# Reordering the start of a two-layer hybrid trunk, and a place of their own for the SSM's in-chunk matrices

### Which function is being tuned?

```python
h = rms_norm(x, norm1)
z = h @ w_in                      # u_a (SSM), v_b (conv), u_c (pool), gates
y_a = s5_mixer(u_a, ...) @ ssm_w_proj
y_b = conv_module(v_b, ...)
y_c = pool_mixer(u_c, ...)
merged = gates[:, :, 0] * y_a + gates[:, :, 1] * y_b + gates[:, :, 2] * y_c
x = x + merged @ w_out
h = rms_norm(x, norm2)
x = x + (jax.nn.silu(h @ w_gate) * (h @ w_up)) @ w_down
# s5_mixer: per group 64 complex states, h_t = Abar h_{t-1} + Bbar u_t,
# y = Re(C h) + D u, then gelu and a gated product
```

### Which lines change?

- Layer 0: the squares of the first block come ahead of all sines; their last three tiles move from ScalarE to VectorE. The norm of each block is put one block further ahead of the projection that reads it; the projections of layer 0 wait for each tile of `apply` and not for all eight. Most constants come after the norms.
- The rows of `u` of block 3 in layer 0 are issued on two queues (SyncE and ScalarE), and ahead of the tables.
- `km` gets a place of its own, and `km_in` is issued earlier in both layers. `cv1`, `wpr` and four `gt` tiles change places for it; the first copy of conv block 1 now waits until rows of two staging tiles have left.
- The first weight slots wait for other pieces of x.

```diff
-            step(g0, 6)
-            step(ra)
             squares(0)
-            step(g0, 2)
             finish(0)
             squares(1)
-            step(g0, 2)
             finish(1)
-            drain(block("u", l, 0))
             squares(2)
-            step(g0, 2)
+            ub = block("u", l, 0)
+            step(ub, 2)
+            finish(2)
+            step(ub, 2)
+            squares(3)
+            step(g0, 3)
             ub = block("u", l, 1)
             step(ub, 2)
-            finish(2)
-            drain(ub)
-            squares(3)
-            step(g0, 2)
+            finish(3)
+            step(g0, 5)
+            step(ub, 2)
+            put("pt_in", l)
             ub = block("u", l, 2)
             step(ub, 2)
-            finish(3)
-            put("pt_in", l)
-            step(ra)
-            drain(ub)
-            step(ra)
             step(g0, 2)
+            step(ra, 3)
+            step(ub, 2)
+            step(g0, 3)
+            ub = block("u", l, 3)
+            step(ub, 2)
+            step(ra, 2)
+            step(g0, 2)
+            step(ub, 2)
             drain(ra)
             want_tabs(l)
-            step(g0, 2)
-            ub = block("u", l, 3)
-            step(ub, 2)
-            step(g0, 2)
-            drain(ub)
             step(g0, 2)
...
-                if k == 6:
+                if k == 3:
                     drain(g0)
...
+                if k == 9:
+                    put("km_in", l)
...
             drain(blocks("u", l, (1, 2, 3)))
+            put("km_in", l)
...
-    KM = at("km", [8, 4, 128], BF16, o_rc + 9216)
-    WPR = at("wpr", [4, 1024], BF16, o_x + 32768)
+    KM = at("km", [8, 4, 128], BF16, o_rb + 8192)
+    WPR = at("wpr", [4, 1024], BF16, o_rb + 8192)
...
         def km_in(l):
             t = ds("km")
-            e.wait_ge(P.sem, P.at("st1", l, 3))
+            e.wait_ge(V.sem, V.at("apply", 2 * l, 3))
+            e.wait_ge(P.sem, P.at("in_mats", l, 3, 1))
             e.wait_ge(ds("k_out").sem, ds("k_out").at(l))
...
-                for h in range(l, 2):
+                for h in range(l or b == 3, 2):
...
+                if b == 1:
+                    e.wait_ge(ds("stg2").sem, ds("stg2").at("c", l, 2))
+                    e.wait_ge(ds("stg3").sem, ds("stg3").at("p", l, 3))
...
+        def square(n, b, kt):
+            if (n, b) == (0, 0) and kt > 4:
+                if kt < 7:
+                    e.wait_ge(*x_sem(n, b, kt))
+                tt(SQ[:, kt], X[:, b, kt], X[:, b, kt], ALU.mult).then_inc(V.sem, V.tick("square", n, b))
```

More of the change, by code:

```diff
@@ L96, in course, with prep @@
     made = [0, 0]
-    def prep(l, ra):
+    def prep(l):
         yield [("z_dt", l)]
         yield [("z_mag", l)]
[L101 to L105, removed]
+        yield [("z_nine", l)]
+        yield [("z_sin", l)]
+        yield [("z_cos", l), ("z_pow", l)]
+        yield [("z_den", l)]
         for what in ("z_f", "z_bre", "z_bim", "z_fbt"):
@@ L182, in ssm @@
                     put("st1", l, pt + 1)
-                    if pt == 2:
-                        put("km_in", l)
                     state["sums"] = pt + 2
@@ L199, in course @@
     put("begin")
-    ra = turns(0, 0, 4)
-    g0 = prep(0, ra)
+    g0, ra = prep(0), turns(0, 0, 4)
     step(g0)
@@ L204, in course @@
     put("k_zero")
+    step(g0)
     for l in range(NL):
@@ L396, in course @@
                 if l + 1 < NL:
-                    gen = prep(l + 1, iter(()))
+                    gen = prep(l + 1)
                 for f in range(2):
@@ L517, in build_once @@
     ACTB = at("actb", [NB, 8, 512], BF16, o_ra)
-    CV = [at("cv%d" % i, [4, 512], F32, o) for i, o in enumerate((o_rb, o_rb + 8192, o_x, o_x + 8192))]
+    CV = [at("cv%d" % i, [4, 512], F32, o) for i, o in enumerate((o_rb, o_x + 32768, o_x, o_x + 8192))]
     WC = at("wc", [16, 2, 9, 16], BF16, o_rc)
@@ L542, in build_once @@
     ACC = [at("acc%d" % i, [3, 512], F32, o_x + 8192 * i) for i in range(2)]
-    GT = [at("gt%d" % i, [512], F32, o_rb + 2048 * i) for i in range(8)]
+    GT = [at("gt%d" % i, [512], F32, (o_x + 24576 if i > 3 else o_rb) + 2048 * i) for i in range(8)]
     ACCE = [at("acce%d" % i, [3, 512], F32, o_rc + 8192 * i) for i in range(2)]
@@ L641, in u_landed @@
     def u_landed(e, l, b):
-        for name in "uv"[:1 + l]:
+        for name in "uv"[:1 + (l or b == 3)]:
             e.wait_ge(ds("%s%d_%d" % (name, l, b)).sem, ds("%s%d_%d" % (name, l, b)).at())
@@ L839, in x_first @@
                 t = ds("slot%d" % n)
-                if n % 2 == 0:
-                    b = (0, 1, 3)[n // 2]
-                    e.wait_ge(ds("x%d_3" % b).sem, ds("x%d_3" % b).at(0))
+                x = {0: "x0_1", 1: "x0_3", 2: "x1_3", 4: "x3_3"}.get(n)
+                if x:
+                    e.wait_ge(ds(x).sem, ds(x).at(0))
                 e.dma_start(out=slot(n)[:, :], in_=d_w[LOADS[n][0], LOADS[n][1]]).then_inc(t.sem, t.tick(n))
@@ L920, in stat @@
                 e.wait_ge(V.sem, V.at("ones"))
-            e.wait_ge(A.sem, A.at("square", n, b, 7))
+            if (n, b) == (0, 0):
+                e.wait_ge(V.sem, V.at("square", n, b))
+                e.wait_ge(A.sem, A.at("square", n, b, 4))
+            else:
+                e.wait_ge(A.sem, A.at("square", n, b, 7))
             chain(ps[:, i], [(ONESB[:, :], SQ[:, kt]) for kt in range(KT)]).then_inc(P.sem, P.tick("stat", n, b))
@@ L930, in proj @@
                 e.wait_ge(*slot_in(n))
-            if h_of is not None:
+            if h_of and h_of > 0:
                 e.wait_ge(V.sem, V.at("apply", h_of, b))
             w = slot(n)
-            chain(ps[:, i], [(w[:, (m * 8 + kt) * 128:(m * 8 + kt + 1) * 128], H[:, b, kt]) for kt in range(KT)]
-                  ).then_inc(P.sem, P.tick(*key))
+            for kt in range(KT):
+                if h_of == 0:
+                    e.wait_ge(V.sem, V.at("apply", 0, b, kt))
+                t = e.matmul(ps[:, i], lhsT=w[:, (m * 8 + kt) * 128:(m * 8 + kt + 1) * 128], rhs=H[:, b, kt], start=kt == 0,
+                             stop=kt == KT - 1)
+            t.then_inc(P.sem, P.tick(*key))
         def u(l, b, m):
@@ L1259, in square @@
         def square(n, b, kt):
+            if (n, b) == (0, 0) and kt > 4:
+                return
             if kt == 0:
@@ L1290, in u_rows @@
         def u_rows(l, b):
-            if l == 0:
+            if l == 0 and b < 3:
                 return
@@ L1588, in apply @@
                     ALU.mult).then_inc(V.sem, V.tick("apply", n, b))
+                V.now["apply", n, b, kt] = V.n
         def c(l, b, m):
@@ L1742, in vector @@
         parts = dict(begin=begin, z_mag=z_mag, turn_w=turn_w, z_nine=z_nine, z_sin=z_sin, z_pow=z_pow, z_den=z_den, z_f=z_f,
-                     z_bre=z_bre, z_bim=z_bim, z_fbt=z_fbt, powers=powers, out_v=out_v, inside=inside, apply=apply, c=c, scan=scan,
+                     z_bre=z_bre, z_bim=z_bim, z_fbt=z_fbt, powers=powers, out_v=out_v, inside=inside, square=square, apply=apply, c=c, scan=scan,
                      sums=sums, pool=pool, ln_sum=ln_sum, ln_stat=ln_stat, ln_apply=ln_apply, glu=glu, merge=merge, w_out=w_out,
```

### What did one profiled run look like?

How to read it: one execution, slowest core, us unless ns; L and a number is a source line. 1 busy time by engine, 2 the same in 40 slices (tenths; PEclk the granted TensorE clock), 3 DMA queues, 4 the chain that set the end, 5 groups by cost and what they waited for, 6 DMA issues and landing times.

```text
span 2051.9 us, 29007 instructions; the slowest of 8 cores (2044.4 to 2051.9 us)
## 1 busy us (share of the span) xinstructions
PE 1946.4 (95%) x10372; PEld 893.2 (44%) x10544; DVE 988.8 (48%) x1437; ACT 630.2 (31%) x1040; POOL 84.9 (4%) x166
## 2 busy tenths in 40 slices
PE   4699999999999999999999979999999999999996
PEld 1245444444444444444444434444444444444443
DVE  6779664444545444422444876444446223233235
ACT  6424762222332103121332258222224110101123
POOL 1001000000000000000000000000000000000000
PEclk9899999999999999999999989999999999999998
DMA  9638741221441133242384864212242220413104
GB/s 234 138 70 158 142 99 21 42 42 21 143 73 31 31 52 74 52 83 33 102 196 92 166 145 82 73 21 42 42 144 42 42 42 7 66 31 52 31 11 164
DMA packets 80171, 160.52 MB, mean 78 GB/s; under 512 B 17696, under 2 KB 50848, under 8 KB 77216
## 3 DMA queue, kind: packets, MB, share of 16 engines
q0 software_dynamic: 22352, 80.19, 23.5%
q1 hardware_dynamic: 55120, 77.41, 12.7%
q10 hardware_dynamic: 2560, 1.05, 0.3%
HBM read 195.68 MB, written 27.39 MB: 109 GB/s over the span
## 4 chain that ended last, share of the span: by engine, by line
PE 89%; ACT 3%; DVE 2%; issue 2%; SPq 2%; DMA 1%; ACTq 1%; DVEq 0%
PE ps L911 85%; PE ps L1068 2%; SPq L697 1%; PE ps L1048 1%; DMA km<-k_mid 1%; ACTq L1297 1%; DVE tmp L1433 1%; ACT sq L1268 1%; DVE tmp L1657 0%; PE ps L1015 0%; PE ps L1019 0%; DMA ud<-stg 0%; PE ps L995 0%; SPq L710 0%; SPq L739 0%
## 5 line engine op out<-in xcount | busy, mean ns | idle before, releaser
L911 PE MATMUL ps<-h,slot 128*128 128x512 bf16 x5255 | 1194.0, 380 | 18.5 <-DVE h L1436 6.9
L911 PEld LDWEIGHTS ps<-h,slot 128*128 128x128 bf16 x5376 | 525.8, 98 | 649.3 <-issue 23.8
L1433 DVE TENSOR_TENSOR actb<-ps,sgf 128x512 bf16<-128x512 f32 x176 | 121.5, 691 | 416.6 <-PE ps L911 396.6
L911 PE MATMUL ps<-actb,slot 128*128 128x512 bf16 x1379 | 304.2, 379 | 1.5
L1415 ACT ACTIVATE sgf<-ps 128x512 f32<-128x512 f32 x176 | 105.0, 597 | 630.3 <-PE ps L911 623.8
L1436 DVE SCALAR_TENSOR_TENSOR acc<-gt,ps 128x512 f32<-128x512 f32 x180 | 123.4, 687 | 238.2 <-PE ps L911 236.4
L1408 ACT ACTIVATE gt<-ps,hb 128x512 f32<-128x512 f32 x192 | 131.0, 687 | 332.8 <-PE ps L911 332.7
L911 PEld LDWEIGHTS ps<-actb,slot 128*128 128x128 bf16 x1408 | 137.8, 98 | 166.1
L1433 DVE TENSOR_TENSOR x<-ps,x 128x512 f32<-128x512 f32 x192 | 130.2, 689 | 134.1 <-PE ps L911 134.1
L854 POOL DMA_DIRECT2D slot<-wts x144 | 76.0, 530 | 1757.8 <-PE ps L911 1589.8
L1268 ACT ACTIVATE sq<-x 128x512 bf16<-128x512 f32 x160 | 94.5, 624 | 116.1 <-DVE x L1436 60.4
(11 more groups left out here) (137 smaller groups left out, 1004.9 us busy)
## 6 DMA issues: line engine op xcount, KB each, us to landing
slot<-wts POOLq DMA_DIRECT2D x150, 512.0 KB, 6.2
x<-xT SPq DMA_DIRECT2D x16, 512.0 KB, 17.1
x<-xT SPq DMA_DIRECT2D x4, 2048.0 KB, 16.4
x_mid<-x SPq DMA_DIRECT2D x4, 2048.0 KB, 8.5
x<-x_mid SPq DMA_DIRECT2D x4, 2048.0 KB, 17.2
outT<-x SPq DMA_DIRECT2D x4, 2048.0 KB, 6.7
uc<-stg SPq DMA_DIRECT2D x64, 64.0 KB, 6.3
hc<-stg SPq DMA_DIRECT2D x32, 128.0 KB, 2.8
```

What stands on the lines that cost most here:

```text
L911: ins = e.matmul(out, lhsT=a, rhs=b, start=k == 0, stop=k == len(pairs) - 1)
L1433: return e.tensor_tensor(out=out, in0=a, in1=b, op=op)
```

### What were the times without the change?

| what | value |
|---|---|
| time, median of 3 runs | 2053.72 us (2052.08 to 2054.45) |
| profiled execution: time, span of its slowest core | 2053.78 us, 2051.9 us |
| TensorE matmul busy | 1946.4 us, 95% of the span |
| VectorE busy | 988.8 us, 48% |
| ScalarE busy | 630.2 us, 31% |
| DMA queue shares of 16 engines | weights and other GpSimd transfers 23.5%, SyncE's and ScalarE's 12.7% |
| chain that ended last | TensorE 89%, ScalarE 3%, VectorE 2%, SyncE's queue 2%, DMA 1% |
| DMA `km<-k_mid` in that chain | 1% |

### What was expected?

TensorE does nearly all the work, so time can be won only where it waits, at two places: layer 1 (-8.5 us) and layer 0 (-8 us). 2053.7 - 16.5 = 2037 us, range 2029 to 2045.

### What happened to the run time?

Run time went up by 1.0%.

The changed kernel takes 2074.85 us (median of 4 runs, 2073.91 to 2076.19) beside 2054.06 us before in the same session: ratio 1.0104, 95% interval 1.0086 to 1.0121. It is slower by 20.8 us. The profiled execution took 2076.19 us.

A forecast was written before the change was run, and what follows sets the result against it.

The forecast's parts named there:

- -8.5 us in layer 1: Layer 1, first SSM output matmuls: the 9.54 us wait for in-chunk matrices goes, last output group runs near 1196; -8.5 us.
- -8 us in layer 0: Layer 0, earlier last rows and norms: TensorE gains 13 us, VectorE less, so the term is -8 us.
- loses its 9.21 us of waiting: Layer 0, VectorE: its 9.21 us of waiting goes, three squares (2.1 us) come, nearly no pause until the scans end.
- near 79: Layer 0, last projections: end near 79, as first small transposes wait for constants (about 10 us on VectorE).
- TensorE's term of -13 us: Layer 0, last SSM rows: in by about 92 with half the issues per queue and no tables ahead; TensorE gains 13 us.
- The way to a slower time that the forecast named: Both layers: constants behind the last norm and conv outputs awaiting pooling rows stall beyond waits removed; near 2059 us, slower 0.03.
- the scan became the bound, as forecast: Layer 1: the scan is the next bound, its last `hprev` ending at 1195.9; last SSM output group about 1196, not 1205.7.

### Why was the prediction wrong?

The forecast was 2037 us, by -8.5 us in layer 1 and -8 us in layer 0. Measured were 2074.85 us, for 2054.06 before. At the median core layer 1 took 5.3 us less up to its output products, and layer 0 took 22.1 us more up to its own (-0.6 at the start of the chunk sums, +20.6 from there to the end of the second conv block, +2.1 behind it).

**The main cause is the place of the constants.** Before, VectorE computed them while it waited for x and for the statistics of the next norm; the change puts most of them behind the last norm. VectorE then stands idle in those gaps, and 11.7 us of its work moves behind the first 100 us (58.9 us busy there on one core after, 68.5 on one before, with three squares more to do). Each engine takes its list in order, so the work pushed back stands in the way of everything after it. The order and the two queues alone, without the matrices' part, took 2070.51 us (ratio 1.0078, 1.0057 to 1.0099); the changed kernel with nothing but the constants put back into the gaps took 2054.37 us (ratio 1.0015, 0.9992 to 1.0038). So the constants' place carries the loss. How much of it is the gaps, and how much that four steps fewer than before were done ahead of the pooling projections (19 for 23; 24 when put back), isn't shown apart.

**How 11.7 us of idle time cost more than that.** TensorE waits for the in-chunk matrices, which are made of the last constants. Their write, 32 issues and 20.4 us on SyncE's queue, comes late (134.81 us for 120.55), and the rows of the conv queue up behind it: VectorE waits 7.62 us, for 0.77 before, and TensorE 4.31 us. With that write put behind the conv rows the kernel took 2061.85 us. Moving four steps of constants ahead of the scan gave about as much, 2064.3 us. In both VectorE was idle early as long as in the change (57.1 and 57.7 us busy in the first 100), so the loss isn't the idle time alone, but also what the late work then holds up. Neither gave all: some 9 us of the stage from the chunk sums to the second conv block stayed with both. Neither showed the lower clock told below, so part of what they saved may be that.

**The step that failed.** For layer 0 the forecast said that VectorE "loses its 9.21 us of waiting ... and works on nearly without a pause until the scans end". It took away the wait that the profile showed at the chunk sums, and didn't ask what VectorE would do in the gaps that the moved constants had filled. The forecast knew that constants came behind the last norm, but put them at about 10 us and charged them to the small transposes alone ("near 79" for the last projections). On one core VectorE was busy for 24.8 us between the last norm's products and the last transposes, which ran at 96. So TensorE's term of -13 us became -0.6 us at the start of the chunk sums, and the stage behind them +20.6 us. The constants' place isn't all that was wrong with this term: with the constants put back into the gaps the chunk sums did start 11 us earlier (93.0 us at the median core), but the stage behind them took 106.3 us for 96.4, as VectorE stood 10.74 us behind ScalarE's sines and TensorE 9.26 us behind the constants of the in-chunk matrices. The way to a slower time that the forecast named, stalls by the constants behind the last norm and by conv outputs that wait for their new place, was the right one for layer 0 (layer 1 had no such stall), at 2059 us and a chance of 0.03, both far too low.

**The two queues.** The rows' wait at the chunk sums did go. But the 8 issues took 6.4 us of ScalarE's own queue and held up the sine tables: VectorE waited 5.69 us for them, and the last transposes came late. With the rows on SyncE alone the transposes ran 4 to 7 us earlier, the rows landed late instead, and the chunk sums started at the same time (103.2 us at the median core, for 103.7).

**Layer 1: the mechanism was right, the size was off.** The wait for the matrices went and the scan became the bound, as forecast (TensorE waited 1.06 us for its last result). The gain was 5.3 us at the median core and not 8.5, since the forecast read the wait of one core. There the stage from the chunk sums to the output products fell from 154.7 to 145.6 us, as forecast; but the lowest core had taken 145.2 us before. And it has a price in layer 0 that the sum left out, though it was named beside it: the matrices' part alone on the old kernel lost 6.5 us there (65.0 us from the second conv block to the output products, for 58.5), as conv outputs wait 14.74 us for pooling rows to leave their new place, and came out at ratio 1.0007 (0.9993 to 1.0021).

**The clock.** The rest of the loss, some 4 us, stays open. A granted clock of 0.81, mostly on one die, comes with the changed kernel and is told below. In the seven (of eight) executions where only one die shows it, its slowest core ended 1.3 to 8.5 us (median 5.4) after the slowest core of the other die, so that the two go together there. But with the rows on SyncE alone the kernel took 2074.05 and 2076.21 us with no core below a mean of 0.981, so there the whole loss came without that clock. With the order and the two queues alone no core was below 0.981 either. What sets the clock off isn't shown.

### What carries over to other kernels?

Work that looks like an obstacle ahead of a critical chain may be filling the waits of that chain: before it is moved, add up the busy time of its engine in that stretch, since what isn't done there is done later, in order, ahead of something else. When a wait in the profile is removed, ask which other input of the same instruction comes next, here the transposes behind the constants, and take only the difference as the gain. On in-order queues, a bulk write issued late (here 20 us of issues) delays whatever small transfer stands behind it.

### What did the hardware show unasked?

In all eight executions of the changed kernel at least two cores, mostly the four of one die, have a mean granted clock of 0.971 to 0.976; of the kernel before, no execution compared here is below 0.984 on any core. In the two profiles, the clock of the four cores of one die falls from 1.00 to 0.81, between the levels of 1.2 and 2.4 GHz, and comes back to 1.00 some 160 us later (159 to 163 us on all eight cores), with some stretches at 0.5 in between. By each core's own time it falls at 103.5 us on two cores and at 79.8 on the other two in the first profile, and at 104.4 and 38.1 us in the second; it ends at 197 to 266 us. On the four cores where it falls at 103 to 105 us TensorE had waited 8 to 9 us (granted clock 0.5) and had started again at 95 to 98 us. On the other four it falls before that wait, so the wait isn't what sets it off. The windows of core 0 in the profiled execution:

```profile
140.00:160.00 20.00, 19.91 (x85) 8.54 (x86) 11.18 (x12) 3.97 (x8) 0.00 (x0) 0.81 0.32 55
180.00:200.00 20.00, 19.82 (x87) 8.60 (x88) 16.97 (x23) 9.17 (x17) 1.06 (x2) 0.81 0.65 107
```

TensorE is full there and still gets through 85 and 87 matmuls, where core 5 at 1.00 did 91 with 17.11 us busy and 110 with 20.00. The stage from the chunk sums to the second conv block took 120.9 to 122.6 us on die 0, and 112.2 us on die 1. None of the profiles of the six edited kernels shows it; one execution of the kernel with its constants back in the gaps has two cores at 0.971 and 0.975, and took 2071.34 us, 17 us above that kernel's median.

The Trainium skill, "TensorE: Matmul & The Clock Gate", Part 1 (The HAM clock gate), tells of a peak-current limiter that takes a whole die to 13/16 of the clock (0.81) and holds it while the load lasts. The level and the whole die agree with the two profiles (0.81 on the four cores of one die), though in one other execution of the changed kernel only two cores have a low mean (0.972 and 0.976). That it is held while the load lasts doesn't agree: the profiled kernel before ran all eight cores at 1.00 from 111 to 208 us, and after the change the 0.81 ended by 266 us while the load went on (core 0 in the profiled execution: TensorE busy for 25.5 of 26 us before the end at 266 us, and for 33.1 of the next 34). What sets it off stays open.
